# The second half of a token gather moves into the second round of the first expert, through four banks instead of eight

## The chip, the cores and the metric

The program runs on one core of a Trainium2 chip. The metric is the device time of one execution in microseconds (us), and the figure given for a kernel is the median of its runs. The engines are PE (TensorE: PE for matmuls, PEld for the weight loads that overlap them), DVE (VectorE), ACT (ScalarE), POOL (GpSimd) and SP (SyncE), which here only issues transfers.

## The reference, cut to what matters

One step of a two-layer decoder, all in 32-bit floats: 256 prompt tokens and 32 sample tokens, N = 288 together, of width D = 1024. The last sub-layer is a mixture of eight SwiGLU experts with a hidden width of 3584, of which each token takes two:

```python
logits = jnp.einsum('btd,de->bte', h, router_w) + router_b
top_v, top_i = lax.top_k(logits, TOP_K)                  # TOP_K = 2 of 8
gates = jax.nn.softmax(top_v, axis=-1)
...
for e in range(N_EXPERTS):
    y = y + combine[..., e:e + 1] * swiglu(h, wg[e], wu[e], wd[e])
```

`swiglu` is `(silu(h @ wg) * (h @ wu)) @ wd`. With two experts per token there are 2N = 576 (token, expert) rows in all.

## The kernel before, in words

**Order by expert.** The kernel works out for each token its two places among the 576 rows, sorted by expert, and copies the tokens into that order with matmuls: `moe_gather` multiplies the tokens `htok` (three blocks of 128, 128 and 32 rows) by one-hot matrices `hot`. The 576 rows are done in two parts of N = 288. Each part has 8 chunks of 128 channels and 3 blocks, so 24 matmuls with 288 columns, accumulated in one of the eight PSUM banks for each chunk. ACT copies the even chunks to `xall`, DVE the odd ones (`gathered`, with the semaphores `all_act` and `all_dve`). Part 0 holds the first rows in this order, the first expert's among them.

**The plan.** Between these steps DVE works out a plan (`moe_plan`, some 55 small instructions ending at line 1055): which expert comes when, and whether it is light (at most 64 rows) or heavy. Expert 0 always comes first, alone. After it come pairs of a heavy and a light expert. An entry of the plan is an item.

**The item loop.** Each engine runs a hardware loop over the items and in it a loop over four rounds. A round is a quarter of the hidden width, 896 columns, and its weights are six tiles: gate, up and down, each as part 0 (512 columns) and part 1 (384 columns). SP fetches them (`moe_round`, line 915) into six places of `ring`, each as soon as PE has read that place's previous tile. `light_round` on PE does `hidden(0)` (gate and up of part 0), `hidden(1)`, turns, and `down(0)`, `down(1)`, with banks 0 to 3. ACT applies the silu, DVE the product, and DVE adds the round's result to `sum_few` (line 839 in round 0, line 842 after it). Banks 4 to 7 hold a heavy expert's sums and are cleared by DVE (line 1095).

**Around the gather.** `take_tokens` on ACT copies an item's tokens to `xe_few` (line 744) and raises `xe_ready`, for which PE waits in each round. In the program before, PE runs both parts of the gather, waits until all 16 chunks are copied, reads the plan's first word and enters the loop. DVE makes the one-hot matrices of part 1 (lines 976 and 977) behind the plan and ahead of its copies of part 0 (line 1089). The matmuls are all recorded on line 1122, a helper's.

Of the kernel before, what the change touches and what calls it, by code (L numbers as in the profile page):

```python
# [14 lines left out]
P = 128  # L15
# [263 lines left out]
def build_program(nc, a, y_p, y_s, k_p, k_s, v_p, v_s, lf_p, lf_s, st_p, st_s, sh_p, sh_s, pool_p, pool_s):  # L279

    ctx = ExitStack()
    with ctx:
# [326 lines left out]
        def after(name, n):  # L609

            return s(name), n + PRIMED[name]
# [3 lines left out]
        def moe_gather(pe, mm):  # L615

            B = banks.tiles
            for part in range(2):
                for blk, (_, w) in enumerate(BLK):
                    pe.wait_ge(s("hot_ready"), 3 * part + blk + 1)  # L620
                    for c in range(DC):
                        if part and blk == 0:
                            pe.wait_ge(s("all_dve" if c % 2 else "all_act"), c // 2 + 1)
                        last = mm(B[c][:, 0:N], htok[0:w, blk, P * c:P * (c + 1)], hot[0:w, part, blk, :], blk == 0, blk == 2)
                        if blk == 2:
                            last.then_inc(s("gather_mm"), 1)
                        elif part == 0 and blk == 0 and c < 4:
                            last.then_inc(s(("moe_down", "moe_turn", "moe_gate", "moe_up")[c]), 2)

        def light_round(pe, mm, R):  # L630

# [141 lines left out]
        def scalar_items(act):  # L773

            B = banks.tiles
            with act.Fori(0, ITEMS) as i:
                held, many, light, both, x, heavy = slot_of_plan(act, i)

                def sums_out(k):
                    for j in range(2):  # L780
                        act.wait_ge(s("moe_acc"), 3 * R + 1 + j)
                        act.activation(outT[:, 2 * j:2 * j + 2, 0:k], B[ACC + j][:, 0:2 * k].rearrange("p (c q) -> p c q", c=2),
                                       ACT.Copy).then_inc(s("out_act"), 1)

                def rows_copied(k):
                    act.wait_ge(*after("rows_out", 32 * x))
                    act.wait_ge(s("moe_rows"), 4 * heavy + 1)
                    act.activation(yrow[:, 0, 0:512], B[0][:, :], ACT.Copy)
                    act.wait_ge(s("moe_rows"), 4 * heavy + 3)
                    act.activation(yrow[0:k - P, 1, 0:512], B[2][0:k - P, :], ACT.Copy).then_inc(s("out_act"), 1)  # L790

                def rows_stored(k):
                    act.dma_start(slab[bass.ds(row, P), :], yrow[:, 0, :]).then_inc(s("rows_out"), 16)
                    act.dma_start(slab[bass.ds(row + P, k - P), :], yrow[0:k - P, 1, :]).then_inc(s("rows_out"), 16)

                with act.If(held + light > 0):
                    with act.Fori(0, ROUNDS) as r:
                        first = act.snap(ROUNDS * x + r, min_val=0, max_val=ROUNDS * ITEMS)
                        R = act.snap(first + r * both, min_val=0, max_val=ROUNDS * ITEMS)
                        with act.If(held > 0):  # L800
                            by_kind(act, many, lambda k: scalar_heavy(act, R, k))
                            with act.If(r == ROUNDS - 1):
                                by_kind(act, many, sums_out)
                        with act.If(light > 0):
                            scalar_light(act, R + both)
                    done = ROUNDS * x + ROUNDS + ROUNDS * both
                    act.wait_ge(*after("moe_up", 4 * done))
                    take_tokens(act, i + 1)
                    with act.If(held > 0):
                        by_kind(act, many, rows_copied)  # L810
                    with act.If(light > 0):
                        act.wait_ge(*after("rows_out", 32 * x))
                        act.wait_ge(*after("moe_act", 5 * done))
                        act.wait_ge(s("xe_ready"), 2 * i + 4)
                        row = act.value_load(plan[0:1, bass.ds(x + ROW * NPLAN, 1)], min_val=0, max_val=2 * N)
                        for p in range(2):
                            act.dma_start(slab[bass.ds(row, HALF), 512 * p:512 * (p + 1)], sum_few[HALF * p:HALF * (p + 1), :])\
                                .then_inc(s("rows_out"), 16)
                    with act.If(held > 0):
                        act.wait_ge(*after("out_act", 3 * heavy + 3))  # L820
                        act.wait_ge(*after("out_dve", 3 * heavy + 3))
                        act.wait_ge(*after("rows_out", 32 * x + 32 * both))
                        row = act.value_load(plan[0:1, bass.ds(x + both + ROW * NPLAN, 1)], min_val=0, max_val=2 * N)
                        by_kind(act, many, rows_stored)
# [31 lines left out]
        def vector_items(dve):  # L856

            B = banks.tiles
            with dve.Fori(0, ITEMS) as i:
# [18 lines left out]
                with dve.If(held + light > 0):  # L878
                    with dve.Fori(0, ROUNDS) as r:
                        first = dve.snap(ROUNDS * x + r, min_val=0, max_val=ROUNDS * ITEMS)  # L880
                        R = dve.snap(first + r * both, min_val=0, max_val=ROUNDS * ITEMS)
                        with dve.If(held > 0):
                            by_kind(dve, many, lambda k: vector_heavy(dve, R, k))
                            with dve.If(r == ROUNDS - 1):
                                by_kind(dve, many, sums_out)
                                dve.wait_ge(*after("out_act", 3 * heavy + 2))
                                for j in range(4):
                                    if j == 2:
                                        dve.wait_ge(*after("out_dve", 3 * heavy + 2))
                                    m = dve.memset(B[ACC + j][:, 0:2 * CAP], 0.0)  # L890
                                m.then_inc(s("acc_zero"), 1)
                        with dve.If(light > 0):
                            vector_light(dve, R + both, r, x)
                    with dve.If(held > 0):
                        by_kind(dve, many, rows_copied)
# [28 lines left out]
        def moe_tensor(pe, mm):  # L924
            pe.wait_ge(s("htok_ready"), 12)
            moe_gather(pe, mm)
            for sem in ("all_act", "all_dve"):
                pe.wait_ge(s(sem), DC)
            pe.wait_ge(*once("planned"))

            with pe.Fori(0, ITEMS) as i:
                held, many, light, both, x, heavy = slot_of_plan(pe, i)

                with pe.If(held + light > 0):
                    with pe.Fori(0, ROUNDS) as r:
# [2 lines left out]
                        pe.wait_ge(*after("out_act", 3 * heavy))  # L938
                        pe.wait_ge(*after("out_dve", 3 * heavy))
                        turn = pe.snap(first + r * both, min_val=0, max_val=ROUNDS * ITEMS)  # L940
                        with pe.If(held > 0):
                            by_kind(pe, many, lambda k: heavy_round(pe, mm, turn, k, heavy))
                        with pe.If(light > 0):
# [4 lines left out]
        def gathered(engine, part, odd):  # L948

            for c in range(odd, DC, 2):  # L950
                engine.wait_ge(s("gather_mm"), DC * part + c + 1)
                yield xall[:, c, N * part:N * (part + 1)], banks.tiles[c][:, 0:N]

        def moe_scalar(act):
            act.activation(small[:, 44:45], ident[:, 0:1], ACT.Silu).then_inc(s("moe_silu"), 2)
            act.activation(small[:, 45:46], ident[:, 0:1], ACT.Copy).then_inc(s("out_act"), 3)
            act.activation(small[:, 46:47], ident[:, 0:1], ACT.Copy).then_inc(s("rows_out"), 32)
            for part in range(2):
                for dst, src in gathered(act, part, 0):
                    act.activation(dst, src, ACT.Copy).then_inc(s("all_act"), 1)  # L960
                if part == 0:
                    act.wait_ge(s("all_act"), DC // 2)
                    act.wait_ge(s("all_dve"), DC // 2)
                    act.wait_ge(*once("planned"))
                    take_tokens(act, 0)
            act.wait_ge(s("all_act"), DC)
            act.wait_ge(s("all_dve"), DC)
            act.wait_ge(*once("pad_zero"))
            scalar_items(act)

# [109 lines left out]
        def moe_vector(dve, do):  # L1080
# [1 line left out]
            dve.memset(small[:, 32:33], 0.0).then_inc(s("moe_act"), 3)  # L1082
            dve.memset(small[:, 33:34], 0.0).then_inc(s("out_dve"), 3)
            moe_plan(dve, do)
            do(dve.tensor_scalar(slot_hi, slot_at, -float(N), None, ALU.add))
            moe_hot(dve, do, 1)
            for part in range(2):
                for dst, src in gathered(dve, part, 1):
                    dve.tensor_copy(dst, src).then_inc(s("all_dve"), 1)
                if part == 0:  # L1090
                    moe_rows(dve, do)
            dve.wait_ge(s("all_act"), DC)
            dve.wait_ge(s("all_dve"), DC)
            for i in range(4):
                m = dve.memset(banks.tiles[ACC + i][:, :], 0.0)
            m.then_inc(s("acc_zero"), 1)
            vector_items(dve)

        def moe_sync(sp):
# [1763 lines left out]
```

## Time and profile before

| | |
|---|---|
| median of 3 runs | 1833.42 us (1832.2 to 1835.81) |
| profiled execution, its own time | 1833.56 us |
| its span, first to last instruction | 1831.7 us |
| mean granted TensorE clock | 0.955 of full speed |
| PE busy | 1671.6 us, 91% of the span |
| bytes moved | 480.19 MB, mean 262 GB/s |
| the gather, part 0 and part 1 | 751.0 to 764.1 us, 765.0 to 781.3 us |
| the first expert, alone | 789.2 to 890.3 us |
| three items of a heavy and a light expert | 893.2 to 1697 us |
| the last expert, alone | 1699 to 1804 us |

The profile is of one execution. Its time stands above its span by 1.9 us, and 0.14 us above the median of the runs. Times in the rows below are counted from the start of the span.

### The profile page before, as it was taken

What the parts mean: (1) busy time and instruction counts of PE and PEld (TensorE: products, weight loads), DVE (VectorE), ACT (ScalarE), POOL (GpSimd) and SP (SyncE); (2) the same over time, 40 slices, a digit from 0 to 9 for tenths busy, and PEclk for the clock granted to TensorE, in tenths of its full rate; (3) what the DMA queues carried; (4) which work ended last, traced back from release to release, by engine and by line L of the source; (5) the groups of instructions that cost most, each with busy time, mean ns of one, the idle gap of its engine ahead of it and who ended that gap; (6) DMA issues with size and microseconds to landing.
All of it is one profiled execution on the core that took longest, in us unless ns stands there. A gap on an engine that the chain in (4) does not pass through costs nothing.

```text
span 1831.7 us, 28188 instructions
## 1 busy us (share of the span) xinstructions
PE 1671.6 (91%) x11184; PEld 1228.8 (67%) x11185; DVE 362.6 (20%) x779; ACT 230.2 (13%) x458; POOL 90.2 (5%) x142
## 2 busy tenths in 40 slices
PE   5999799889999995977999999999999999999873
PEld 3677676667777774732678798698779678877321
DVE  2225754520111138510000000100001000001002
ACT  2014333210000013200100000100000100000001
POOL 4000420100000004000000000000000000000001
PEclk8999899899999998788999999999999999999987
DMA  9762234732665553059979879899999999999994
GB/s 337 255 238 92 85 97 95 268 125 94 227 230 207 193 194 142 1 210 389 392 242 336 317 286 332 300 348 357 349 342 367 345 317 350 377 348 340 393 387 179
DMA packets 234963, 480.19 MB, mean 262 GB/s; under 512 B 16320, under 2 KB 90436, under 8 KB 234756
## 3 DMA queue, kind: packets, MB, share of 16 engines
q1 hardware_dynamic: 229259, 470.47, 71.7%
q0 software_dynamic: 4080, 5.44, 1.0%
q10 hardware_dynamic: 1552, 3.28, 0.5%
q8 instruction: 52, 0.85, 0.2%
q14 instruction: 20, 0.16, 0.0%
HBM read 472.13 MB, written 7.38 MB: 262 GB/s over the span
## 4 chain that ended last, share of the span: by engine, by line
PE 81%; DMA 7%; DVE 5%; SPq 3%; issue 2%; ACT 1%; ACTq 0%; DVEq 0%
PE bank L1122 79%; DMA ring<-in_moe_w_up 5%; DMA ring<-in_ada_w 1%; SPq L2772 1%; SPq L2779 1%; SPq L2754 1%; DVE wide L2175 0%; DVE wide L2596 0%; DMA ring<-in_state_rwkv 0%; PE bank L728 0%; DVE ring L2458 0%; PE bank L1781 0%; ACT other L761 0%; PE bank L1308 0%; SPq L2803 0%
## 5 line engine op out<-in xcount | busy, mean ns | idle before, releaser
L1122 PE MATMUL bank<-wide,ring 128*128 128x144 f32 (+4 forms) x4560 | 686.7, 317 | 16.5 <-DVE wide L2187 9.3
L1122 PEld LDWEIGHTS bank<-wide,ring 128*128 128x128 f32 (+2 forms) x4560 | 608.1, 183 | 100.0 <-issue 33.9
L1122 PE MATMUL bank<-ring 128*64 128x512 f32 (+4 forms) x1824 | 294.2, 477 | 40.4 <-DMA ring<-in_moe_w_up 26.8
L1122 PE MATMUL bank<-other,ring 128*128 128x144 f32 (+3 forms) x1760 | 269.4, 321 | 0.0
L1122 PEld LDWEIGHTS bank<-other,ring 128*128 128x128 f32 (+1 forms) x1760 | 245.5, 187 | 24.1 <-issue 5.0
L1122 PEld LDWEIGHTS bank<-ring 128*64 128x64 f32 (+2 forms) x1824 | 118.8, 147 | 196.2 <-issue 188.3
L1122 PE MATMUL bank<-ring,other 128*64 128x512 f32 x560 | 128.0, 596 | 8.4 <-ACT other L761 8.4
L834 DVE TENSOR_TENSOR other<-other,bank 64x512 f32<-64x512 f32 (+1 forms) x40 | 24.5, 613 | 442.0 <-ACT other L758 442.0
L1122 PEld LDWEIGHTS bank<-ring,other 128*64 128x64 f32 x560 | 38.4, 137 | 75.4 <-issue 64.3
L852 DVE TENSOR_TENSOR other<-other,bank 128x288 f32<-128x288 f32 (+3 forms) x48 | 20.9, 436 | 339.2 <-PE bank L1122 313.0
L1122 PEld LDWEIGHTS bank<-const,other 64*128 64x128 f32 (+3 forms) x624 | 54.4, 165 | 34.3 <-issue 27.8
L758 ACT ACTIVATE other<-bank 64x512 f32<-64x512 f32 (+1 forms) x40 | 21.6, 540 | 394.5 <-PE bank L1122 382.6
L771 ACT ACTIVATE other<-bank 128x288 f32<-128x288 f32 (+3 forms) x48 | 18.9, 396 | 350.1 <-PE bank L1122 331.5
L1122 PE MATMUL bank<-const,other 64*128 64x64 f32 (+4 forms) x624 | 61.4, 262 | 1.0 <-DVE other L834 0.7
L1810 ACT ACTIVATE other<-bank 128x512 f32<-128x512 f32 (+6 forms) x71 | 35.6, 527 | 180.4 <-PE bank L1122 147.4
L1122 PE MATMUL bank<-ring,silucT 128*32 128x512 f32 x384 | 50.0, 653 | 5.9 <-DMA ring<-in_ada_w 5.9
L2733 POOL TENSOR_TENSOR small<-const 128x1 f32<-128x1 f32 x1 | 0.2, 193 | 1061.8 <-DMA expert_rows<-ring 1061.8
L2553 DVE TENSOR_TENSOR other<-other,bank 128x288 f32<-128x288 f32 x22 | 10.0, 454 | 163.7 <-PE bank L1122 163.7
L2091 ACT ACTIVATE other<-bank 128x288 f32<-128x288 f32 x22 | 9.0, 410 | 217.4 <-PE bank L1122 217.4
L1122 PE MATMUL bank<-other 128*128 128x288 f32 (+3 forms) x128 | 33.2, 437 | 2.9 <-DVE other L977 1.8
L761 ACT ACTIVATE other<-bank 128x256 f32<-128x256 f32 (+1 forms) x40 | 14.3, 357 | 157.1 <-PE bank L1122 157.1
L1122 PEld LDWEIGHTS bank<-other 128*128 128x128 f32 (+2 forms) x128 | 22.2, 205 | 12.5 <-issue 3.2
(361 smaller groups left out, 859.8 us busy)
## 6 DMA issues: line engine op xcount, KB each, us to landing
ring<-in_moe_w_gate SPq DMA_DIRECT2D x32, 2048.0 KB, 8.2
ring<-in_moe_w_up SPq DMA_DIRECT2D x32, 2048.0 KB, 12.8
ring<-in_moe_w_down SPq DMA_DIRECT2D x32, 2048.0 KB, 16.7
ring<-in_ada_w SPq DMA_DIRECT2D x24, 2048.0 KB, 11.4
ring<-in_moe_w_gate SPq DMA_DIRECT2D x32, 1536.0 KB, 11.2
ring<-in_moe_w_up SPq DMA_DIRECT2D x32, 1536.0 KB, 14.9
ring<-in_moe_w_down SPq DMA_DIRECT2D x32, 1536.0 KB, 16.5
ring<-in_w_in SPq DMA_DIRECT2D x5, 2048.0 KB, 9.2
```

What stands on the lines that cost most here:

```text
L758: act.activation(sg[0:HALF, part, 0:P * n], B[part][HALF:P, 0:P * n], ACT.Silu).then_inc(s("moe_silu"), 2)
L761: act.activation(eaT_few[:, j0:j0 + n, :], B[TURN + part][:, 0:n * HALF].rearrange("p (j q) -> p j q", j=n), ACT.Copy).then_inc(s("moe_sil ...
L771: act.activation(sg[:, p % 2, 0:w], B[2 * (p % 2)][:, 0:w], ACT.Silu).then_inc(s("moe_silu"), 3 if p == 3 else 1)
L834: dve.tensor_tensor(ea[0:HALF, part, 0:P * n], sg[0:HALF, part, 0:P * n], B[part][0:HALF, 0:P * n], ALU.mult)\
L852: dve.tensor_tensor(eaT[:, 2 * p:2 * p + n, 0:k], sg[:, p % 2, 0:n * k].rearrange("p (c q) -> p c q", c=n), B[2 * (p % 2) + 1][:, 0:n * k] ...
L1122: return pe.matmul(out, lhsT, rhs, start=start, stop=stop, skip_group_check=True)
L1810: me.give(act.activation(out, in_, ACT.Copy), sem)
L2091: me.give(act.activation(ffsilu[:, n % 2, :], banks[f"gate{n}"][:, 0:N], ACT.Silu), s("silu_ready"))
L2553: do(TT(ffact[:, i % 2, n % 4, :], ffsilu[:, n % 2, :], banks[f"up{n}"][:, 0:N], ALU.mult), s("act_ready"))
L2754: sp.dma_start(dst, src).then_inc(s(f"slot{place_of(g)}"), 16)
L2772: return sp.value_load(pages[0:1, NPG * q + j:NPG * q + j + 1], min_val=0, max_val=a["cache_fox_k"].shape[1] - 1)
L2779: sp.dma_start(dst, src).then_inc(s(sem), 16)
```

## The change

`moe_gather` on PE keeps part 0 only. Part 1 becomes a function `gather_rest` that PE calls inside the item loop, under a test that holds in round 1 of item 0 alone. It waits until DVE has added up round 0 of the first expert (`moe_act` at 5), goes chunk by chunk instead of block by block, uses banks 0 to 3 twice over (chunk c goes to bank c % 4, and from chunk 4 on PE waits for the copy of the chunk four before), and ends with a wait for all copies. ACT and DVE make their copies of part 1 under the same test in their own loops. Ahead of the loop PE and ACT now wait for the copies of part 0 alone. On DVE the copies of part 0 and the clearing of banks 4 to 7 come right behind the plan, then the one-hot matrices of part 1 and the row numbers (`moe_rows`).

```diff
         def moe_gather(pe, mm):
-            for part in range(2):
-                for blk, (_, w) in enumerate(BLK):
-                    pe.wait_ge(s("hot_ready"), 3 * part + blk + 1)
-                    for c in range(DC):
-                        if part and blk == 0:
-                            pe.wait_ge(s("all_dve" if c % 2 else "all_act"), c // 2 + 1)
...
+            for blk, (_, w) in enumerate(BLK):
+                pe.wait_ge(s("hot_ready"), blk + 1)
+                for c in range(DC):
+                    last = mm(B[c][:, 0:N], htok[0:w, blk, P * c:P * (c + 1)], hot[0:w, 0, blk, :], blk == 0, blk == 2)
...
+        def gather_rest(pe, mm):
+            B = banks.tiles
+            pe.wait_ge(*after("moe_act", 5))
+            pe.wait_ge(s("hot_ready"), 6)
+            for c in range(DC):
+                if c >= 4:
+                    pe.wait_ge(s("all_dve" if c % 2 else "all_act"), 4 + (c - 4) // 2 + 1)
                 for blk, (_, w) in enumerate(BLK):
+                    last = mm(B[c % 4][:, 0:N], htok[0:w, blk, P * c:P * (c + 1)], hot[0:w, 1, blk, :], blk == 0, blk == 2)
+                last.then_inc(s("gather_mm"), 1)
+            for sem in ("all_act", "all_dve"):
+                pe.wait_ge(s(sem), DC)
...  scalar_items, round loop (vector_items: the same with chunks 1, 3, 5, 7, and no waits after them)
+                        quarter = act.snap(ROUNDS * i + r, min_val=0, max_val=ROUNDS * ITEMS)
+                        with act.If(quarter == 1):
+                            for dst, src in gathered(act, 1, 0):
+                                act.activation(dst, src, ACT.Copy).then_inc(s("all_act"), 1)
+                            act.wait_ge(s("all_act"), DC)
+                            act.wait_ge(s("all_dve"), DC)
...  moe_tensor
             for sem in ("all_act", "all_dve"):
-                pe.wait_ge(s(sem), DC)
+                pe.wait_ge(s(sem), DC // 2)
...
                         turn = pe.snap(first + r * both, min_val=0, max_val=ROUNDS * ITEMS)
+                        quarter = pe.snap(ROUNDS * i + r, min_val=0, max_val=ROUNDS * ITEMS)
+                        with pe.If(quarter == 1):
+                            gather_rest(pe, mm)
...  moe_vector, behind moe_plan
-            do(dve.tensor_scalar(slot_hi, slot_at, -float(N), None, ALU.add))
-            moe_hot(dve, do, 1)
-            for part in range(2):
-                for dst, src in gathered(dve, part, 1):
-                    dve.tensor_copy(dst, src).then_inc(s("all_dve"), 1)
-                if part == 0:
-                    moe_rows(dve, do)
-            dve.wait_ge(s("all_act"), DC)
-            dve.wait_ge(s("all_dve"), DC)
+            for dst, src in gathered(dve, 0, 1):
+                dve.tensor_copy(dst, src).then_inc(s("all_dve"), 1)
+            dve.wait_ge(s("all_act"), DC // 2)
+            dve.wait_ge(s("all_dve"), DC // 2)
             for i in range(4):
                 m = dve.memset(banks.tiles[ACC + i][:, :], 0.0)
             m.then_inc(s("acc_zero"), 1)
+            do(dve.tensor_scalar(slot_hi, slot_at, -float(N), None, ALU.add))
+            moe_hot(dve, do, 1)
+            moe_rows(dve, do)
             vector_items(dve)
```

`moe_scalar` on ACT loses its copies of part 1 and the two waits behind them in the same way.

## Rows read from the trace of the kernel before

**Rows 1.** The page, part 4: the chain that ended last, by engine.

```profile
PE 81%; DMA 7%; DVE 5%; SPq 3%; issue 2%; ACT 1%; ACTq 0%; DVEq 0%
```

**Rows 2.** Timeline of PE, gather to second item: start, us, work, [idle before <- releaser].

```profile
767.36 13.95 PE L1122 MATMUL bank<-other 128*128 128x288 f32 x46 [1.05 <-DVE wide L1089]
789.16 12.64 PE L1122 MATMUL bank<-ring 128*64 128x512 f32 x56 [7.86 <-issue]
...
811.57 7.04 PE L1122 MATMUL bank<-ring 128*64 128x512 f32 x32
819.76 4.09 PE L1122 MATMUL bank<-ring 128*64 128x384 f32 x24 [1.16 <-DMA ring<-in_moe_w_up]
...
830.98 2.79 PE L1122 MATMUL bank<-ring,other 128*64 128x512 f32 x12 [0.42 <-ACT other L761]
839.55 13.04 PE L1122 MATMUL bank<-ring 128*64 128x512 f32 x56 [5.78 <-DMA ring<-in_moe_w_up]
...
867.79 12.58 PE L1122 MATMUL bank<-ring 128*64 128x512 f32 x56 [5.26 <-DMA ring<-in_moe_w_up]
...
893.18 33.68 PE L1122 MATMUL bank<-wide,ring 128*128 128x176 f32 x224 [2.88 <-issue]
```

**Rows 3.** Timeline of SP: its issues of the expert weights.

```profile
797.99 0.37 SPq L915 DMA_DIRECT2D ring<-in_moe_w_gate  x1
798.40 0.58 SPq L915 DMA_DIRECT2D ring<-in_moe_w_up  x1
...
818.67 0.37 SPq L915 DMA_DIRECT2D ring<-in_moe_w_gate  x1
```

**Rows 4.** Windows: length, then busy us (count) by engine, PEclk, DMA share, GB/s.

```profile
751.00:764.00 13.00, 12.99 (x48) 9.29 (x48) 10.93 (x58) 3.31 (x8) 0.00 (x0) 0.92 0.00 1
764.90:781.40 16.50, 15.28 (x48) 10.52 (x48) 7.69 (x29) 2.36 (x6) 0.00 (x0) 0.78 0.00 1
...
789.10:801.70 12.60, 12.54 (x56) 4.71 (x56) 0.68 (x1) 0.59 (x1) 0.00 (x0) 0.86 0.21 61
801.70:811.60 9.90, 9.48 (x54) 4.31 (x54) 0.55 (x1) 1.20 (x3) 0.00 (x0) 1.00 1.05 390
```

**Rows 5.** Timeline of DVE and ACT around the gather and after round 0.

```profile
763.58 0.18 DVE L1055 CAST ring<-low 1x48 int32<-1x48 f32 x1
...
766.84 1.55 DVE L1089 COPY wide<-bank 128x288 f32<-128x288 f32 x4
...
770.15 0.63 ACT L744 ACTIVATE ring<-wide 128x512 f32 x1 [6.52 <-issue]
770.68 0.18 ACT L749 ACTIVATE small<-const 128x1 f32<-128x1 f32 x1
...
781.35 0.46 DVE L1089 COPY wide<-bank 128x288 f32<-128x288 f32 x1 [0.51 <-PE bank L1122]
...
811.91 0.69 DVE L839 COPY ring<-bank 128x512 f32<-128x512 f32 x1 [6.17 <-PE bank L1122]
```

**Rows 6.** DMA view, 782 to 800 us: a queue (packets, MB, share); an issue (us to landing).

```profile
q8 instruction: 3, 0.05, 1.3%
...
ring<-in_moe_w_up SPq DMA_DIRECT2D x1, 2048.0 KB, 12.8
```

**Rows 7.** Chain that ended last, 940 to 1190 us: start, us, what.

```profile
943.57 3.54 issue
...
968.12 70.73 PE bank L1122 x442
...
1038.87 0.34 ACT other L761
...
1185.09 0.32 issue
...
1188.10 1.41 issue
```

**Rows 8.** DMA view, 960 to 1185 us: the only instruction queue with packets.

```profile
q14 instruction: 2, 0.02, 0.0%
```

More of the change, by code:

```diff
@@ L617, in moe_gather @@
             B = banks.tiles
-            for part in range(2):
-                for blk, (_, w) in enumerate(BLK):
-                    pe.wait_ge(s("hot_ready"), 3 * part + blk + 1)
-                    for c in range(DC):
-                        if part and blk == 0:
-                            pe.wait_ge(s("all_dve" if c % 2 else "all_act"), c // 2 + 1)
[L624 to L628, printed above, removed]
+            for blk, (_, w) in enumerate(BLK):
+                pe.wait_ge(s("hot_ready"), blk + 1)
+                for c in range(DC):
+                    last = mm(B[c][:, 0:N], htok[0:w, blk, P * c:P * (c + 1)], hot[0:w, 0, blk, :], blk == 0, blk == 2)
+                    if blk == 2:
+                        last.then_inc(s("gather_mm"), 1)
+                    elif blk == 0 and c < 4:
+                        last.then_inc(s(("moe_down", "moe_turn", "moe_gate", "moe_up")[c]), 2)
+        def gather_rest(pe, mm):
[5 more added lines that the diff above has]
+                    pe.wait_ge(s("all_dve" if c % 2 else "all_act"), 4 + (c - 4) // 2 + 1)
+                for blk, (_, w) in enumerate(BLK):
+                    last = mm(B[c % 4][:, 0:N], htok[0:w, blk, P * c:P * (c + 1)], hot[0:w, 1, blk, :], blk == 0, blk == 2)
+                last.then_inc(s("gather_mm"), 1)
+            for sem in ("all_act", "all_dve"):
+                pe.wait_ge(s(sem), DC)
         def light_round(pe, mm, R):
@@ L881, in vector_items @@
                         R = dve.snap(first + r * both, min_val=0, max_val=ROUNDS * ITEMS)
+                        quarter = dve.snap(ROUNDS * i + r, min_val=0, max_val=ROUNDS * ITEMS)
+                        with dve.If(quarter == 1):
+                            for dst, src in gathered(dve, 1, 1):
+                                dve.tensor_copy(dst, src).then_inc(s("all_dve"), 1)
                         with dve.If(held > 0):
@@ L951, in gathered @@
                 engine.wait_ge(s("gather_mm"), DC * part + c + 1)
-                yield xall[:, c, N * part:N * (part + 1)], banks.tiles[c][:, 0:N]
+                yield xall[:, c, N * part:N * (part + 1)], banks.tiles[c % 4 if part else c][:, 0:N]
         def moe_scalar(act):
@@ L957, in moe_scalar @@
             act.activation(small[:, 46:47], ident[:, 0:1], ACT.Copy).then_inc(s("rows_out"), 32)
-            for part in range(2):
-                for dst, src in gathered(act, part, 0):
-                    act.activation(dst, src, ACT.Copy).then_inc(s("all_act"), 1)
-                if part == 0:
[L962 to L967, printed above, removed]
+            for dst, src in gathered(act, 0, 0):
+                act.activation(dst, src, ACT.Copy).then_inc(s("all_act"), 1)
+            act.wait_ge(s("all_act"), DC // 2)
+            act.wait_ge(s("all_dve"), DC // 2)
+            act.wait_ge(*once("planned"))
+            take_tokens(act, 0)
             act.wait_ge(*once("pad_zero"))
@@ L1084, in moe_vector @@
             moe_plan(dve, do)
-            do(dve.tensor_scalar(slot_hi, slot_at, -float(N), None, ALU.add))
-            moe_hot(dve, do, 1)
-            for part in range(2):
-                for dst, src in gathered(dve, part, 1):
-                    dve.tensor_copy(dst, src).then_inc(s("all_dve"), 1)
-                if part == 0:
-                    moe_rows(dve, do)
-            dve.wait_ge(s("all_act"), DC)
-            dve.wait_ge(s("all_dve"), DC)
+            for dst, src in gathered(dve, 0, 1):
+                dve.tensor_copy(dst, src).then_inc(s("all_dve"), 1)
+            dve.wait_ge(s("all_act"), DC // 2)
+            dve.wait_ge(s("all_dve"), DC // 2)
             for i in range(4):
```

## The prediction

> **What bounds the kernel now.** I read the chain that ended last first: 81% of it is PE and 7% DMA [rows 1]. So moving PE work about gains nothing by itself; a gain must come from time in which PE stands still on that chain. I then went through the PE timeline around the change [rows 2]. The reader is to see three things there. PE stands still for 7.86 us between the end of the gather and the first matmul of the first expert. It waits for weights three times in that expert, 1.16, 5.78 and 5.26 us, 12.2 us in all. And round 1 starts at 811.57 us with no wait at all.
>
> Why the later rounds wait shows in SP's issues [rows 3] beside the windows [rows 4]. DMA moves nothing while the gather runs (share 0.00): round 0's six tiles have landed, and no place of the ring comes free until PE has done `hidden(0)` of round 0, at 797.99 us, 8.83 us behind its first matmul. From then on DMA runs without a gap, at 390 GB/s in the window that shows it. A round's six tiles are 3 x 2048 KB + 3 x 1536 KB = 11.01 MB, 28.2 us at that rate, and rounds 2 and 3 do start 28.24 us apart (839.55 and 867.79). PE's round 1 ends at 833.77 (830.98 + 2.79), 21.0 us behind its start without its wait [rows 2]. So the first expert is bound by DMA from its first release on, and behind it the paired rounds are bound by PE. What the first expert gains at its end, the rest of the kernel keeps: a paired round shows 70.73 us of matmuls without a break [rows 7], and the last expert's weights too are released by PE.
>
> **The head, part by part.** The plan's last instruction ends at 763.76 us. DVE's four copies of part 0 took 1.55 us [rows 5]; they now follow at once and end at 765.34 instead of 768.39, because the one-hot matrices of part 1 no longer stand ahead of them. PE's part 0 ends near 764 [rows 4]. PE then has to pass a wait for copies that fell at 781.81 before (the last copy, 781.35 + 0.46), and came to its first matmul 7.35 us later, at 789.16. If all of that follows the copies, the first matmul comes at 765.34 + 7.35 = 772.7. But `xe_ready` comes later than it used to, seen from there: ACT ended its two copies of `take_tokens` at 770.86, 2.47 us behind DVE's last copy, so now at 767.8. If the whole 7.35 us lay behind that wait, the first matmul would come at 775.2. I take the middle way, by the nearest row: ACT, which unpacks the same plan word, needed 1.76 us from DVE's last copy to its own first instruction. If PE needs as long, it waits for ACT at 767.1 until 767.8 and has 5.6 us left: 773.4. The new test costs a few register instructions, 0.3 us by estimate: the 1.41 us between items [rows 7] hold several such tests and waits. That gives 773.7, so everything in round 0, and its first release of a place, comes 15.5 us earlier. What DVE now does behind its copies (clearing four banks, the one-hot matrices, 766.84 - 763.76 = 3.1 us, and some fifteen small instructions for the row numbers) has until `hidden(0)` ends, at 773.7 + 8.8 = 782.5: 17 us, so it is hidden. Without that cover each us of it would count, since ACT and PE wait for DVE's product.
>
> **The gather in round 1.** This is what the 15.5 us pay for. Round 0's sum left DVE at 812.60 (811.91 + 0.69), 23.44 us behind the first matmul. PE now waits for it: 773.7 + 23.44 = 797.1. From such a sum to the next PE work that waits for it took 0.32 us [rows 7], so the gather starts at 797.5. Its 24 matmuls were busy 12.99 us at a granted clock of 0.92 and 15.28 us at 0.78 [rows 4]; either product is 11.9 to 12.0 us at 1.00, which was granted from 801.7 on before, and round 0 has warmed PE here too. I take 12.0; 15.3 is the bound for a clock that falls in the wait ahead of it. Four banks cost nothing by the rows: a chunk is three matmuls or 1.5 us, a copy ends about 0.5 us after its chunk, and a bank is used again three chunks later. The last copy ends 0.5 us behind the last matmul (781.31 to 781.81), and from a copy that PE waits for in its loop to its next matmul it took 1.41 us [rows 7]. Round 1 then starts at 797.5 + 12.0 + 0.5 + 1.4 = 811.4, against 811.57 before: PE is no further on than it was.
>
> **What is won all the same.** Round 1's loads go out 15.5 us earlier and have all but landed when round 1 starts: from the release at 773.7 + 8.8 = 782.5 they take 1.7 us to begin (61 GB/s over 12.6 us are 0.77 MB by 801.7, so the stream began at 799.7, against an issue at 797.99 [rows 3, 4]) and 28.2 us to land, until 812.4. Before, they were still streaming when round 2's first tile was asked for at 818.67, and that tile queued behind them. Now that tile, asked for 7.1 us into round 1, finds the queue empty. With an empty queue the up tile landed 12.8 us after its issue [rows 6], and it is issued 0.4 us behind the gate tile: so 20.3 us into round 1. PE ends round 1 after 21.0 us, and round 2 starts with no wait, at about 832.4. The queue is then never dry again: round 3's first release comes 7.1 us into round 2, 28 us into round 1, and round 2's other four loads (6.82 MB, 17.5 us at 390 GB/s) last until 20.3 + 17.5 = 37.8 us into it. So round 3 starts 20.3 + 28.24 + 0.1 = 48.7 us into round 1, where it was 56.2 (867.79 - 811.57). That is 7.5 us won, plus 0.2 from the start of round 1: **7.7 us**. DMA is idle for 6 us near 812 to 818; that is where the other half of the 15.5 us goes.
>
> **What the tests cost.** Each engine has one more test in every round. Inside an item it is hidden: paired rounds follow one another with only 0.34 us of ACT between 70.73 us of matmuls [rows 7], so PE's instructions are read well ahead. In the rounds that wait for DMA it is hidden by the wait. It shows at the four starts of later items, where PE waits on copies: I put 0.2 us each, at most a quarter of the 1.41 us (1.4 us in all), so 0.8 us.
>
> The sum is 7.7 - 0.8 = 6.9 us. Against the profiled execution's own 1833.56 us that is 1826.7; the median of the runs stands 0.14 us lower, so I say **1826.5 us**.
>
> **Fetching instructions.** The largest unknown is whether PE finds its code at hand. An instruction queue moved 3 packets in the stall at the loop's entry [rows 6], and the first jump out of a heavy round to the light code stood still for 3.54 us [rows 7]. Three further paired rounds that make the same jumps show no such stall and not one packet on that queue [rows 8]. So the loop's code stays on the core once it is read. The Trainium skill has a rule that speaks against this change: "Runtime: NRT & Kernel Launch", section "Instruction fetch mechanics", says that a taken branch to a target outside a window of two blocks has to fetch it before work goes on, and that there is no cache to help. By that rule the jumps over the new body would cost what the slower case below does, 1865.5 us; by the rows they cost nothing more, 1826.5. The trace disagrees with the rule for this loop.
>
> **The rivals.** About 0.2% or 3.7 us is what a measurement of this kernel can tell from no change.
>
> *PE is late to round 1.* If the jump into the gather, or from it to the light code, stalls 3.54 us more, round 1 starts at 814.9 and the gain is 3.4 us: 1830.0. With the clock at 0.78 as well it is 0.1 us: 1833.3. For it: a jump stalled so long once [rows 7], and here PE stands at a wait just ahead of it, with no queue of matmuls to cover it. Against it: the light code has just run in round 0, and later paired rounds find theirs at hand [rows 8]. I give it 0.14; it decides from a lateness of 3.2 us on.
>
> *The whole head start is kept.* If the loads ran on without the dry spell, 15.5 us would be won: 1818. Against it: round 2's first place is released by `hidden(0)` of round 1, which stands behind the gather, and the terms' best bounds (772.7 + 23.44 + 0.32 + 11.9 + 0.6) start round 1 at 809.0, a gain of 10.1 us. I give over 11 us 0.06.
>
> *Slower.* The loop is longer by 24 matmuls beside the 421 that stand in it. If that is what no longer fits on the core, the jump from heavy to light code stalls 3.54 us in each paired round instead of in the first only. There are 12 paired rounds, so 11 more stalls, 39 us: 1865.5. It decides from three such stalls on (10.6 us). For it: code does come in while the loop runs, with stalls [rows 6, 7]. Against it: the gather's code stood directly ahead of the loop and now stands at its head, so that little else is shifted, and an item uses one of the two heavy bodies only. I give it 0.07.
>
> **How the numbers follow.** The forecast, a gain between 3.7 and 11 us, has 0.73. Faster is 0.73 + 0.06 = 0.79, the same 0.14, slower 0.07. The terms' bounds give 1823.3 (round 1 at 809.0, tests free) and 1836 (first matmul at 775.5, the gather 15.3 us, a jump of 3.54 us more, tests 1.4 us), the latter only with all of them at once. The range is 1822 to 1832.5: it leaves out the kept head start, the slower case and the worst third of a late PE, about 0.18.
>
> **What would show it.** In the changed profile the first light matmul should come at 773 to 775 us, the gather's matmuls (128x288) at 797 to 810, round 1 at 811 to 812 with DMA quiet for some 6 us before its first release, no DMA wait ahead of round 2, one of about 6 us ahead of round 3 at 860, and the first heavy matmul at 885 to 886. A paired round should last what it did, 70.73 + 0.34 us [rows 7]. The forecast fails if round 1 starts behind 815 us, or if packets of that instruction queue (q8) turn up in paired rounds that had none.

## The result, and the profile after

The changed kernel takes **1998.91 us** (1995.81 to 1999.61, 4 runs) against 1832.81 us before (4 runs): a ratio of 1.0901, 95% interval 1.0882 to 1.092. It is 166 us slower, where 7 us faster was forecast. The profiled execution took 1995.81 us, its span is 1993.9 us.

First the page after, parts 3 and 4: the instruction queue, and the chain by engine. They answer to [rows 1]. The same queue moved 52 packets, 0.85 MB, in the kernel before.

```profile
q8 instruction: 118, 1.93, 0.4%
...
PE 76%; issue 9%; DVE 5%; DMA 5%; SPq 3%; ACT 1%; ACTq 0%; DVEq 0%
```

"issue", time in which PE waits for nothing that the profile shows, went from 2% to 9% of the span. The timeline of PE after the change, beside [rows 2], shows where:

```profile
745.05 13.09 PE L1140 MATMUL bank<-other 128*128 128x288 f32 x48 [1.00 <-DVE other L997]
768.96 12.96 PE L1140 MATMUL bank<-ring 128*64 128x512 f32 x56 [10.82 <-DVE low L1098]
...
792.76 14.83 PE L1140 MATMUL bank<-other 128*128 128x288 f32 x48 [0.92 <-DVE ring L856]
809.73 12.65 PE L1140 MATMUL bank<-ring 128*64 128x512 f32 x56 [2.14 <-issue]
...
860.32 13.36 PE L1140 MATMUL bank<-ring 128*64 128x512 f32 x56 [5.80 <-DMA ring<-in_moe_w_up]
...
886.90 36.41 PE L1140 MATMUL bank<-wide,ring 128*128 128x176 f32 x224 [3.30 <-issue]
...
1185.30 29.37 PE L1140 MATMUL bank<-wide,ring 128*128 128x144 f32 x224 [2.59 <-issue]
...
1267.20 1.08 PE L1140 MATMUL bank<-wide,ring 128*128 128x144 f32 x3 [18.00 <-issue]
...
1352.22 1.08 PE L1140 MATMUL bank<-wide,ring 128*128 128x144 f32 x3 [18.01 <-issue]
...
1863.74 13.40 PE L1140 MATMUL bank<-ring 128*64 128x512 f32 x56 [11.74 <-issue]
```

Up to 1185 us, which holds the first expert and the whole first paired item, almost nothing is lost (2.1 us in that item). From the second round of item 2 on, PE stands still for 18 us ahead of every heavy round: seven times in items 2 and 3 (18.0 to 18.9 us), and 11.7 us ahead of the last expert. The chain in order of time shows one such round:

```profile
1249.38 0.70 DVE ring L856
1250.08 17.12 issue
1267.20 1.08 PE bank L1140 x3
1268.29 1.72 issue
1270.01 61.00 PE bank L1140 x427
...
1331.41 2.85 PE bank L1140 x12
```

Before, the same stretch was one piece:

```profile
1248.95 61.77 PE bank L1122 x442
...
1310.74 0.34 ACT other L761
```

The round lasts 85.0 us (1267.20 to 1352.22) instead of 62.2. Of the 22.8 us, 18.0 and 1.7 are stalls. The other 3.1 go with a lower clock: the round's matmuls were busy 64.66 us at a granted clock of 0.94, behind a stall at 0.64, where the same round before was busy 61.76 us at 1.00. The first two of these windows belong to the first expert, the last two are stall and round (columns as in [rows 4], the last line is the kernel before):

```profile
792.70:807.60 14.90, 14.83 (x48) 7.76 (x48) 1.38 (x4) 1.64 (x4) 0.00 (x0) 1.00 1.05 395
...
809.70:822.30 12.60, 12.57 (x56) 5.25 (x56) 0.68 (x1) 0.59 (x1) 0.00 (x0) 0.86 0.20 60
...
1249.20:1267.20 18.00, 0.01 (x2) 0.00 (x1) 0.69 (x1) 0.00 (x0) 0.00 (x0) 0.64 0.96 357
1267.20:1334.00 66.80, 64.66 (x442) 51.95 (x442) 2.89 (x6) 3.32 (x8) 0.00 (x0) 0.94 0.65 234
...
1248.95:1311.13 62.18, 61.76 (x443) 49.26 (x443) 3.58 (x7) 3.31 (x8) 0.00 (x0) 1.00 0.97 354
```

PE was not short of weights: the profile names no DMA wait here, and the gate and up tiles that the round begins with were asked for at 1235.64 and 1236.24 us, 31 us ahead of its first matmul, where such tiles land 8.2 and 12.7 us after their issue (medians of the page). What came in beside the weights is code. The instruction queue between 1250 and 1440 us, where the kernel before shows no packet on it:

```profile
q8 instruction: 23, 0.38, 0.9%
```

The whole difference lies here. From the first heavy matmul to the end it is 1107.0 us (886.90 to 1993.9) against 938.5 before, so 168.5 us more: 2.1 in item 1, 87.2 in item 2 with the step into item 3, 81.7 in item 3 with the step into the last expert, and -2.4 in the last expert. The spans differ by 162.2 us, since the first heavy matmul came 6.3 us earlier.

### The profile page after: what moved, and what is told of

Same layout as the page of the kernel before. It is cut to its first block, busy times and chain, and to the rows that moved or that the text cites. A ratio compares the mean times of both kernels' runs of the same rounds, so it can differ in the third digit from the quotient of the medians.

```text
span 1993.9 us, 28270 instructions
## 1 busy us (share of the span) xinstructions
PE 1696.3 (85%) x11184; PEld 1249.2 (63%) x11185; DVE 362.6 (18%) x779; ACT 230.6 (12%) x458; POOL 90.2 (5%) x142
## 3 DMA queue, kind: packets, MB, share of 16 engines
q8 instruction: 118, 1.93, 0.4%
## 4 chain that ended last, share of the span: by engine, by line
PE 76%; issue 9%; DVE 5%; DMA 5%; SPq 3%; ACT 1%; ACTq 0%; DVEq 0%
PE bank L1140 75%; DMA ring<-in_moe_w_up 4%; DMA ring<-in_ada_w 1%; SPq L2790 1%; SPq L2797 1%; SPq L2772 0%; DVE wide L2193 0%; DVE wide L2614 0%; PE bank L739 0%; DVE ring L859 0%; ACT other L772 0%; DVE ring L2476 0%; DMA ring<-in_state_rwkv 0%; PE bank L1799 0%; PE bank L1326 0%
## 5 line engine op out<-in xcount | busy, mean ns | idle before, releaser
L1140 PE MATMUL bank<-wide,ring 128*128 128x144 f32 (+4 forms) x4560 | 712.8, 324 | 152.0 <-issue 142.7
L1140 PEld LDWEIGHTS bank<-wide,ring 128*128 128x128 f32 (+2 forms) x4560 | 631.8, 189 | 238.3 <-issue 169.9
L1140 PE MATMUL bank<-wide,other 128*128 128x288 f32 x80 | 23.2, 451 | 5.9 <-DVE wide L2554 4.3
## 6 DMA issues: line engine op xcount, KB each, us to landing
ring<-in_moe_w_up SPq DMA_DIRECT2D x32, 2048.0 KB, 12.7
```

Source lines behind the costliest of these rows:

```text
L1140: return pe.matmul(out, lhsT, rhs, start=start, stop=stop, skip_group_check=True)
```

## The experiments

**1. The changed kernel, moved by 100 instructions.**

```diff
             pe.wait_ge(s("const_loaded"), 16)
+            for _ in range(200):     # two waits make one instruction
+                pe.wait_ge(s("const_loaded"), 16)
```

> The changed kernel with 100 satisfied waits more on PE at its very start, so that the code of the item loop lies 100 instructions further on; the work is the same. Theory A (what costs the time is that the blocks of code that a round of PE's loop touches no longer stay on the core, and that hangs on where the loop begins): by the stall that begins after three matmul records of the second heavy body, the loop begins some 204 instructions into a block of 256, and now at 48 of the next, so that its round and the block behind it come to 8 blocks instead of 9. The 18 us stalls ahead of the heavy rounds of the second and third item go, large instruction packets in the paired rounds fall to none, and the time is 1826 us (1822 to 1831). Theory B (the loop's code has become too long by the gather, wherever it lies): 1999 us as before. Theory C (the gather, its waits or its four banks in the loop cost the time): 1999 us.

Measured: 1847.47 us, ratio 1.0088 (1.0074 to 1.0102). The same work with the same code, 100 instructions further on, is 151 us faster: B and C fall as causes of these 151 us. But it is 21 us over A's figure. Shorter stalls came up elsewhere, in the timeline of PE:

```profile
818.34 13.58 PE L1140 MATMUL bank<-ring 128*64 128x512 f32 x56 [5.35 <-issue]
848.51 13.85 PE L1140 MATMUL bank<-ring 128*64 128x512 f32 x56 [6.67 <-issue]
...
1457.31 29.96 PE L1140 MATMUL bank<-wide,ring 128*128 128x144 f32 x224 [8.43 <-issue]
```

**2. The kernel before, moved by 180 instructions** (the same edit with 360).

> The kernel before with 180 satisfied waits more on PE at its very start and nothing of the change. Theory A, if the blocks of a round and the one read ahead of it count: the loop now begins some 225 instructions into its block, the light code ends in the eighth block and the next one is read ahead, so 9: stalls of about 18 us in seven heavy rounds as in the changed kernel, 1980 to 2010 us. Theory A, if only the blocks of the whole loop count (8 here at any place): 1833 us. Theories B and C: 1833 us, with at most 5 us for the waits.

Measured: 1852.14 us, ratio 1.0115 (1.0096 to 1.0133). No repeated stall; one of 5.69 us, and the gather began 7.5 us later behind the added waits. My count had been wrong: I had counted blocks that a round steps over. A round with the second body touches blocks 0 and 3 to 7; with the block behind each stretch, which is read ahead, that is 8.

**3. The kernel before with a body of 24 matmuls that never runs.**

```diff
+                        quarter = pe.snap(ROUNDS * i + r, ...)
+                        with pe.If(quarter == ROUNDS * ITEMS):     # never
+                            ... 24 matmuls of the gather
                         with pe.If(held > 0):
```

> The kernel before with a body of 24 matmuls at the head of the round loop on PE, like the moved gather, that is never run; the loop begins where it did. Theory A: the light code ends in the seventh block (45 + 1721 = 1766 of 1792 instructions), so a round and the block behind it are 8 blocks: 1833 us. Theory B (length alone): 1990 to 2005 us. Theory C: 1833 us.

Measured: 1841.45 us, ratio 1.0057 (1.0038 to 1.0075). The longer loop alone doesn't cost 166 us, which again speaks against B; its 10.5 us, where A expected none, come with single stalls of 6.55 and 8.42 us, ahead of round 1 of the first expert and of item 3, two of the three places of run 1.

**4. The changed kernel with one copy of the code for the rows**, which makes the loop 77 instructions shorter behind the light code. For items of 144 rows it turns 32 columns more, which nobody stores.

```diff
-    by_kind(pe, many, lambda k: heavy_rows(pe, k, heavy, ...))
+    heavy_rows(pe, CAP, heavy, ...)
```

> The changed kernel with one copy of the code that turns a heavy item's sums into rows, for 176 rows in place of one each for 176 and 144; it stands behind the light code, and the loop is 77 instructions shorter and begins where it did. Theory A, if the blocks of a round and the one read ahead count: nothing changes for a round, which ends in the eighth block: 1999 us. Theory A, if the blocks of the whole loop count: they are 8 again instead of 9: 1826 us. Theory B: between, if the limit lies between the two lengths, else 1999 us. Theory C: 1999 us.

Measured: 2000.25 us, ratio 1.0924 (1.0904 to 1.0944): no change. So the length of the whole loop is not what the repeated stalls hang on, but the code that one round goes through. With runs 1 to 4 the rule of A became: 8 blocks stay; a round stalls each time if the blocks that it touches, with the one behind each stretch, come to 9.

**5. The changed kernel, moved by 20 instructions.**

> The changed kernel with 20 satisfied waits more on PE at its start. Theory A, refined by the first four runs: PE keeps 8 blocks of 256 instructions, and a round whose blocks, with the block behind each piece of them that is read ahead, come to 9 reads them again each time. Shifted by 20, the loop begins near 224 instead of 204 of its block. A round with the second heavy body (144 rows, items 2 and 3) now has 8 blocks, one with the first body (176 rows, item 1) now has 9. So the 18 us stalls leave items 2 and 3 and appear in three or four rounds of item 1, which had none: 1890 to 1930 us. A rival, that a longer loop or the gather in it costs the time wherever it lies: stalls stay in items 2 and 3, 1999 us.

Measured: 1918.33 us, ratio 1.0469 (1.045 to 1.0488). The stalls did move, and 20 instructions at the program's start are all that differs. Timeline of PE:

```profile
980.09 36.02 PE L1140 MATMUL bank<-wide,ring 128*128 128x176 f32 x224 [11.02 <-issue]
1037.56 13.60 PE L1140 MATMUL bank<-ring 128*64 128x512 f32 x56 [4.74 <-issue]
1072.06 36.12 PE L1140 MATMUL bank<-wide,ring 128*128 128x176 f32 x224 [10.96 <-issue]
...
1526.61 29.38 PE L1140 MATMUL bank<-wide,ring 128*128 128x144 f32 x224 [2.55 <-issue]
```

Three rounds of item 1, clean in the changed kernel, now wait 11 us ahead of the heavy code and 4.5 us ahead of the light; items 2 and 3 are clean but for 8.6 us at a start and one of 11.2 us. The place is A's; the size, 11 + 4.5 instead of 18, was not expected.

**6. The gather's body behind the light code**, run at the end of round 0.

```diff
-                        with pe.If(quarter == 1):
-                            gather_rest(pe, mm)
                         ...
                         with pe.If(light > 0):
                             light_round(pe, mm, turn + both)
+                        with pe.If(quarter == 0):
+                            gather_rest(pe, mm)
```

> The change with the body of the moved gather put behind the light code of the round loop, to run at the end of round 0 of item 0: the same place in time, the same number of instructions, the loop begins where it does in the changed kernel. Theory A: a round no longer steps over the body between the loop's head and the heavy code, so each kind of round has 8 blocks: no 18 us stalls, 1825 to 1838 us, most likely 1831. The rival, that length or the gather itself costs the time: 1999 us.

Measured: 1839.64 us, ratio 1.0038 (1.0025 to 1.0052). Same work, same moment, same length: 159 us less than the changed kernel. It is still 0.4% slower than before, and 2 us above the range expected, by one stall in item 2 (6.09 us, and 2.7 us of lower clock behind it); both rows are of PE's timeline:

```profile
891.06 35.09 PE L1140 MATMUL bank<-wide,ring 128*128 128x176 f32 x224 [2.87 <-issue]
...
1257.12 30.38 PE L1140 MATMUL bank<-wide,ring 128*128 128x144 f32 x224 [6.09 <-issue]
```

**7. The same, one round later** (`quarter == 1` on PE, 2 on ACT and DVE, `moe_act` at 10).

> As the run before it, with the gather one round later, behind round 1 of item 0, where PE waits for weights (5.78 us in the kernel before) and the weights of round 2 have been asked for. Theory A: 8 blocks, no 18 us stalls. Worked out from the changed kernel's profile, round 3 of the first expert then starts about 84 us behind the first matmul instead of 91: 1824 us (1818 to 1832).

Measured: 1835.22 us, ratio 1.0017 (1.0008 to 1.0026). The first expert did as expected: from the gather's first matmul to the first heavy one it is 133.6 us (751.22 to 884.78), where the kernel before needs 142.2 and run 6 needs 141.0. The stall in item 2 (6.12 us) took it back, and the time is 3 us above the range expected.

**8. Nothing of the change but code and place:** the kernel before with the body that never runs, moved by 160 instructions.

> The kernel before with a body of 24 matmuls at the head of the round loop that is never run, and 160 satisfied waits on PE at its start, so that the loop begins near 205 of its block as in the changed kernel. Nothing else of the change. Theory A: rounds with the second heavy body have 9 blocks: 18 us stalls in seven rounds of items 2 and 3, 1985 to 2015 us. The rival, that the gather's work or waits in the loop cost the time: 1840 to 1855 us, as the kernel with the body at the other place.

Measured: 2006.9 us, ratio 1.0952 (1.0928 to 1.0977). The whole loss is there without the gather being moved, with the same stalls in PE's timeline:

```profile
1282.90 1.32 PE L1128 MATMUL bank<-wide,ring 128*128 128x144 f32 x4 [17.98 <-issue]
...
1367.57 1.32 PE L1128 MATMUL bank<-wide,ring 128*128 128x144 f32 x4 [18.18 <-issue]
```

**9. Run 7 moved by 97 instructions**, so that head, heavy bodies and light code lie as in the kernel before; the waits stand where PE is idle.

```diff
+            for _ in range(100): pe.wait_ge(s("const_loaded"), 16)
             pe.wait_ge(s("h_ready"), 3 * DC)     # ahead of the pooling's last rows
...
+            for _ in range(94): pe.wait_ge(s("const_loaded"), 16)
             b = banks.open(pe, "route", (s("logits"), 3))
```

> The gather behind round 1, its body behind the light code, and 97 satisfied waits on PE where it stands idle before the router, so that the loop begins near 45 of its block as in the kernel before and the head, both heavy bodies and the light code lie against the blocks as they do there. Theory A (where the code lies against the blocks decides the fetch stalls): the single 6.1 us stall in item 2, which the same kernel without the shift had, goes: 1826 us (1821 to 1830). If that stall came from the longer loop, it stays: 1835 us. A stall of 8.4 us at the start of item 3, as with the loop at 45 and 48 in two runs above, may appear, since the code for the rows lies there likewise: then 1833 us.

Measured: 1843.06 us, ratio 1.0055 (1.0041 to 1.0069). A miss. The stall within item 2 went, but others came at the starts of item 3 and of the last expert. PE's timeline:

```profile
1181.59 27.70 PE L1140 MATMUL bank<-wide,ring 128*128 128x144 f32 x224 [2.31 <-issue]
...
1447.29 1.56 PE L1140 MATMUL bank<-wide,ring 128*128 128x144 f32 x5 [13.89 <-issue]
1451.09 29.94 PE L1140 MATMUL bank<-wide,ring 128*128 128x144 f32 x219 [2.23 <-issue]
...
1713.25 12.47 PE L1140 MATMUL bank<-ring 128*64 128x512 f32 x56 [8.11 <-issue]
```

**10. Run 9 with one copy of the code for the rows** (the edit of run 4).

> The run before it with one copy of the code for the rows in place of two, so that the loop ends 0.2 of a block into its eighth block, nearly as in the kernel before (0.1), not 0.5. Theory A: no fetch stall that the kernel before doesn't have, 1825 us (1821 to 1829), and 1 to 8 us less than the run before it. If only the length or the gather counted: as the run before it.

Measured: **1824.28 us**, ratio 0.9953 (0.994 to 0.9967). Faster than the kernel before, as expected, by 0.5%, and 18.8 us less than run 9, where 1 to 8 were expected. PE's instruction queue shows no packet between 1250 and 1700 us, as in the kernel before.

**11. Run 10 with the gather block by block within each four chunks.**

```diff
-            for c in range(DC):
-                ... wait for the copy of chunk c - 4
-                for blk, (_, w) in enumerate(BLK):
+            for half in range(2):
+                for blk, (_, w) in enumerate(BLK):
+                    for c in range(4 * half, 4 * half + 4):
+                        ... wait for the copy of chunk c - 4, at blk == 0
```

> The run before it with the gather block by block within each four chunks, in place of chunk by chunk. In the changed kernel the gather's matmuls took 14.83 us at a granted clock of 1.00, with 0.39 us of no weight load at each change between 128 and 32 rows of weights, 16 of them; here 4 are left. Theory: the 24 matmuls take 12.2 us and the time falls by 2 to 3 us: 1822.5 us. If the order doesn't count: as the run before it.

Measured: **1822.71 us** (1820.31 to 1825.66), ratio 0.9943 (0.9929 to 0.9957), the best of all. The gather's matmuls fell from 14.83 to 12.49 us:

```profile
821.89 12.49 PE L1142 MATMUL bank<-other 128*128 128x288 f32 x48 [0.82 <-DVE ring L861]
```

The runs as a whole are 1.6 us below those of run 10 (1822.66 to 1826.44), which their spread doesn't tell apart.

All kernels by the rule of A, counted from the code, with the block behind each stretch that is run:

| kernel | loop begins at | blocks, item 1 | blocks, items 2 and 3 | stalls in every round |
|---|---|---|---|---|
| before | 45 | 7 | 8 | none |
| changed, and run 4 | 204 | 8 | 9 | items 2 and 3 |
| run 1 | 48 | 7 | 7 | none |
| run 2 | 225 | 8 | 8 | none |
| run 3 | 45 | 7 | 7 | none |
| run 5 | 224 | 9 | 8 | item 1 |
| runs 6 and 7 | 204 | 8 | 8 | none |
| run 8 | 205 | 8 | 9 | items 2 and 3 |
| runs 9 to 11 | 45 | 7 | 8 | none |

The packets bear the count out. In the changed kernel a stalling round moves nine on the instruction queue, so all its blocks come in again (1250 to 1335 us; the next two rounds, a stalling round of runs 4 and 8 each and two of run 5 show nine as well):

```profile
q8 instruction: 9, 0.15, 0.8%
```

In the stall of 18 us packets begin at 1250.4, 1256.5, 1262.1, 1262.9 and 1267.6 us, in run 5's first stall of 11 us at 970.2, 976.3 and 982.0. By estimate from these starts, PE waits for code in steps of about 6 us, three in the first case and two in the second; run 5 meets others ahead of its light code (1032.4, 1033.0).

## Why the prediction was wrong

**The step that failed** is in the part on fetching: "So the loop's code stays on the core once it is read", and with it "by the rows they cost nothing more". It was true of the kernel before, whose rounds come to just 8 blocks, but it says nothing of how near the limit that is. Runs 6 and 8 settle it: the same work with the body elsewhere is without the loss, and the body alone, never run, at that place has it. The slower rival named this mechanism and its condition, code being "what no longer fits on the core", and had 0.07; the sign named for it, packets of that queue in paired rounds, came. Its price was wrong too: 11 stalls of 3.54 us at the jump from heavy to light code, 39 us. Measured are 18.0 us at the way back from the light code to the heavy code, 22.8 us a round with the second stall and the clock, in the rounds of two items, plus the steps between items: 168.5 us. "Little else is shifted" was the argument against it; 20 instructions decide (run 5).

On the rule of the Trainium skill ("Runtime: NRT & Kernel Launch", section "Instruction fetch mechanics") I said that the trace disagrees. The part that nothing is kept for reuse does disagree, still: in the kernel before, rounds that jump over hundreds of instructions run with no packet of PE's queue [rows 8]. The part that a jump to code that isn't there costs a fetch holds, and its stalls were larger than the row that I priced it by.

**The first expert** was right in kind, and its sum was not. Counted from the gather's first matmul (745.05 after, 751.01 before; what lies ahead is the same code, and this start varies: 748.10 in run 3, 751.22 in run 7):

- The head: the first light matmul comes 23.9 us behind, 38.2 before; 14.2 us won, 15.5 forecast.
- The gather started 23.8 us behind it, as forecast, and round 1 came 2.14 us behind its last matmul, 1.9 forecast. The tests cost 0.45 us at an item's start (2.59 against 2.14 idle), 0.2 forecast.
- The gather took 14.83 us at a granted clock of 1.00, where the sum has 12.0. I had scaled the rows by the clock and not asked about the order. In the changed order each chunk goes from 128-row weights to 32-row weights and back, and PE's weight loads break off for 0.39 us at each change:

```profile
792.76 0.78 PEld L1140 LDWEIGHTS bank<-other 128*128 128x128 f32 x4 [1.80 <-DVE ring L856]
793.93 0.29 PEld L1140 LDWEIGHTS bank<-other 32*128 32x128 f32 x2 [0.39 <-issue]
794.61 0.78 PEld L1140 LDWEIGHTS bank<-other 128*128 128x128 f32 x4 [0.39 <-issue]
```

- So round 1 started 4.1 us later than before (64.7 against 60.6 us behind), where 0.2 earlier was forecast. DMA did run dry (60 GB/s from 809.7 to 822.3), and round 2 did start with no wait.
- Round 3 started 50.6 us into round 1 (48.7 forecast, 56.2 before): round 1 itself took 22.4 us instead of 21.0, its clock at 0.86 behind the 2.1 us pause.
- The first heavy matmul came 141.9 us behind the gather's start, 142.2 before: 0.3 us won, 7.7 forecast.

So even with all code at hand, the change would have been within what can be told from no change; run 6, with the gather at the same moment, won 1.2 us there. The better place is one round later, behind the release that keeps DMA busy: 8.6 us (run 7), and 7.7 and 9.2 us of the whole time once no fetch is added (runs 10 and 11).

**What stays open.** The rule of 9 blocks was fitted on six kernels and held for the places of the stalls in the seven after them. It doesn't cover the single stalls of 5 to 14 us where 8 blocks or fewer are counted (runs 1, 2, 3, 6, 7, 9, and items 2 and 3 of run 5). Why a step of the fetch takes about 6 us, which of the nine fetches PE waits for in which layout, and which block gives way to which were not found.

## What to carry to other kernels

Before code goes into a loop on PE, count the blocks of code that one trip touches, with the one read ahead behind each jump: a row of no instruction packets shows that it fits, not that there is room. In this kernel 8 blocks ran free of repeated stalls and 9 did not. A rare body belongs behind the common path, not between the loop's head and what most trips run (159 us in run 6), and it can pay to merge two nearly equal copies of code (18.8 us in run 10, nothing in run 4). When a kernel changes by a per cent or more after an edit that moves little work, look at "issue" ahead of PE's first matmul in a trip and at the instruction queue, and move the loop by some instructions: if the time jumps, suspect the fetch first.

## What the runs showed of the hardware that was not expected

- 20 instructions at the start of a program changed its time by 81 us (1998.91 to 1918.33), 100 by 151 us. A change that does nothing (run 8) cost 9.5%.
- With one block of code too many for a trip, all nine came in again each time, and PE stood still for up to 18 us ahead of a round.
- An accumulation that alternates weights of 128 and 32 rows took 0.31 us a matmul record at full clock (14.83 / 48) against 0.26 with the changes grouped (12.49 / 48).
